# Split of a 1024-column subtraction between VectorE and GpSimd: by halves of each step, or by whole steps, in the attention of a four-layer backbone

## The chip, the cores and the metric

One core of one Trainium2 chip. The metric is the device time of one execution in microseconds, the median of three runs. The kernel is one program of four layers and about 82,000 instructions.

## The reference, cut to what matters

Four layers with the token mixers MLA, GQA, windowed GQA with a sink (SWA), and MLA again. 256 context tokens read only themselves. 1024 latent tokens read 512 cached context keys and their own 1024 keys (in SWA only those up to 128 tokens away). There are 16 heads, and the arithmetic is f32.

```python
def attend(qb):
    s = jnp.einsum('bqhgd,bkhd->bhgqk', qb, k) * scale
    if sink is not None:
        sb = jnp.broadcast_to(sink.reshape(...), s.shape[:-1] + (1,))
        p = jax.nn.softmax(jnp.concatenate([s, sb], axis=-1), axis=-1)[..., :-1]
    else:
        p = jax.nn.softmax(s, axis=-1)
    return jnp.einsum('bhgqk,bkhd->bqhgd', p.astype(v.dtype), v)
```

## The kernel before, in words

**Numbers in two halves.** TensorE multiplies f16. Every f32 factor is kept as a pair hi + lo of f16 tiles, with hi the rounded value and lo the rest. For the probabilities this is done inside attention: ScalarE computes the exponential of the scores twice, once as f32 (`p_f`, L2309) and once as f16 (`p_hi`, L2316), and `p_lo = p_f - p_hi` is a subtraction of two tiles in SBUF, written as f16.

**Steps.** Each attention stage goes over 8 pairs of heads. A head has 13 steps in MLA and GQA: steps 0 to 5 are the key tiles of queries 0 to 511 (unit 0), steps 6 to 11 those of queries 512 to 1023 (unit 1), each with 1024 columns of scores, and step 12 the context queries (unit 2) with 512 columns. In SWA a head has 9 steps: per unit two of 1024 columns, one of 896 and one of 512, and then one of 512. At step p each engine does, in its own fixed order:

- TensorE (PE): the scores of step p (L2233), which wait until `p_hi` of step p-2 is done as the two score banks alternate; up to three entries of a list (below), two of them between and behind the score matmuls; then the product with V of step p-3 (L2207 to L2212), which waits for both halves of `p_lo`.
- ScalarE (ACT): a row copy where the list has one (`q_slots`, L2082, in SWA also `exp_sink`), `p_f`, the evacuation of a finished unit (`o_den`, L2292), `p_hi`. `p_f` has three buffers, `p_hi` and `p_lo` four.
- VectorE (DVE): the first entry of the list, `p_lo` of step p-1, the second entry, a reciprocal, further entries.
- GpSimd (POOL): for SWA `add_sink`; `norm` (`o_normed`, L2398) one step after a unit's evacuation, that is at steps 9, 2 and 3 in MLA and GQA; its part of `p_lo`; after steps of `out_step`, or at the end of the second head, `split_out` (L1973, L1975), which splits the gated output into hi and lo.

**Who does `p_lo`.** Of each step, DVE subtracts columns 0 to cols/2 (L2357, semaphore `s_pl`), and POOL, after DVE, the other half (L2421, semaphore `s_pp`). `wait_lo` waits for both.

**The list.** The maximum of each query over all keys is found one head ahead: an entry `max` is one matmul of PE into one of three banks (L1996), and one `TENSOR_REDUCE` of DVE out of it (L2052, 26 per head in MLA and GQA, 18 in SWA). The last `max` of a unit is followed on DVE by two small operations (L2059, and L2067 or L2064) that make `neg_max`. An entry `turn(u)` is PE's transposition of that (L2021), which waits for `neg_max`, and ACT's copy of it into a row beside the queries (L2082); the first scores of unit u wait for the copy. The entry `ada` computes a part of the next layer's modulation. `own[j]` and `ahead[j]` say which entries are issued at step j, for the head itself and for the next one. `a_`, `b_`, `c_` are the `max` entries of units 0, 1, 2. The next entry for a bank waits on PE until the entry three before it has been taken (`wait_bank`).

Of the kernel before, what the change touches and what calls it, by code (L numbers as in the profile page):

```python
# [64 lines left out]
def above_zero(value):  # L65

    return not isinstance(value, int) or value > 0
# [19 lines left out]
class Program:  # L87
# [1593 lines left out]
    def attention(self, kind, Q, K, ada_layer, nxt, make_values, v_home=None, o_home=None):  # L1681
# [6 lines left out]
        mla, swa = kind == 0, kind == 2  # L1688
# [54 lines left out]
        NS = len(steps)  # L1743
# [18 lines left out]
        a_, b_, c_ = maxima_of(0), maxima_of(1), maxima_of(2)  # L1762
        turn = lambda u: ("turn", u)
# [3 lines left out]

        mod = [("ada",)] if ada else []
        if swa:
            own = [b_[5:7] + c_[:1], b_[7:] + c_[1:], [turn(1)], [turn(2)], [], [], [], [], []]  # L1770
            ahead = [[], [], [], a_[:2], a_[2:4], a_[4:6], a_[6:] + b_[:1], b_[1:3] + mod, [turn(0)] + b_[3:5]]
        else:
            own = [b_[6:9], b_[9:11] + c_[:1], b_[11:] + c_[1:], [turn(1)], [turn(2)]] + [[]] * 8
            ahead = [[]] * 4 + [a_[:2], a_[2:4], a_[4:6], a_[6:8], a_[8:10], a_[10:], b_[:3], mod + b_[3:4],
                                [turn(0)] + b_[4:6]]
        order = [e for step in ahead for e in step] + [e for step in own for e in step]
        NE = len(order)
        NM = NE - 6 - ada
# [24 lines left out]
        def items(b, j, last):  # L1803

            if last and b == 1:
                return [n for n in at_step[b][j] if stream[b][n][0] == 0 and stream[b][n][1][0] != "out"]
            return at_step[b][j]
# [6 lines left out]
        P2 = 2 * NS  # L1814
        NB = HEADS // 2
# [3 lines left out]
        def slot(i, p):  # L1819

            return (i * P2 + p) % 4

        def wait_lo(eng, i, p):

            eng.wait_ge(s_pl.h, s_pl.base + i * P2 + p + 1)
            eng.wait_ge(s_pp.h, s_pp.base + i * P2 + p + 1)

        s_pp = S("p_lo_pool")
        s_ld = [S(f"head_landed{b}") for b in range(2)]
# [2 lines left out]
        s_row, s_sc, s_p32, s_ph, s_pl, s_av = (S("ones_beside_v"), S("scores"), S("p_f32"), S("p_hi"), S("p_lo"), S("pv"))  # L1832
# [25 lines left out]
        def pairs_of_heads(eng, body):  # L1858

            for i in range(NB):  # L1860
                body(i, i == 0, i == NB - 1)

        def load_v(sp, h, kv, b):
            src = self.VS[at(h if mla else kv)].rearrange("a p s t c -> (a p) s t c")
            sp.dma_start(V[:, b, :, HD:2 * HD], src[:, 0]).then_inc(s_lv[b].h, 16)
            sp.dma_start(V[:, b, :, 0:HD], src[:, 1]).then_inc(s_lv[b].h, 16)
# [238 lines left out]
            act.preload_act_table_set(ORDER_SET)  # L2105

        before = [n for n, (d, e) in enumerate(stream[1]) if d == 1]
        at_tile = [3, 3, 4, 5, 5, 6, 7, 7, 8, 8, 9, 9, 10, 10, 10, 10, 10] if swa else [3 + k * 2 // 5 for k in range(NE)]
        make_values(dict(n=len(before), at_tile=lambda k: at_tile[k], load_v=lambda sp: load_v(sp, 0, 0, 0),
                         emit=lambda pe, k: emit_entry(pe, -1, 1, before[k]),  # L2110
                         take=lambda dve, k: take_entry(dve, -1, 1, before[k]),
# [9 lines left out]
        p32 = sb("p_f32", [P, 3, 1024], F32)  # L2121
        ph = sb("p_hi", [P, 4, 1024], F16)
        pl = sb("p_lo", [P, 4, 1024], F16)
# [10 lines left out]
        with nc.Block() as block:  # L2134
# [186 lines left out]
            @block.vector  # L2321
            def _(dve):

                def inverse(i, p, first):

                    e = p - LAG - 1
                    if e < 0 and first:
                        return
                    q = e % P2
                    u = steps[q % NS][0]  # L2330
                    if q % NS != last_of[u]:
                        return
                    un = 3 * (q // NS) + u - (6 if e < 0 else 0)
                    b = q // NS
                    nt = units[u][1] // P
                    dve.wait_ge(s_ev.h, s_ev.base + i * 6 + un + 1)
                    den = o_raw[:, un % 2, 0:nt, HD]
                    if swa:
                        dve.wait_ge(s_den.h, s_den.base + i * 6 + un + 1)
                    dve.reciprocal(rd[:, un % 2, 0:nt], den).then_inc(s_rd.h, 1)  # L2340

                def body(i, first, last):
                    for p in range(P2 + (LAG + 1 if last else 0)):
                        b = p // NS
                        found = items(b, p % NS, last) if p < P2 else []
                        for k in found[:1]:
                            take_entry(dve, i, b, k)
                        if p <= P2 and not (first and p == 0):

                            q = (p - 1) % P2  # L2350
                            cols = steps[q % NS][2]
                            g = i * P2 + p - 1
                            dve.wait_ge(s_ph.h, s_ph.base + g + 1)

                            if above_zero(g - 3):
                                dve.wait_ge(s_av.h, s_av.base + g - 3)
                            dve.tensor_tensor(pl[:, g % 4, 0:cols // 2], p32[:, g % 3, 0:cols // 2], ph[:, g % 4, 0:cols // 2],  # L2357
                                              ALU.subtract).then_inc(s_pl.h, 1)
                        for k in found[1:2]:
                            take_entry(dve, i, b, k)  # L2360
                        inverse(i, p, first)
                        for k in found[2:]:
                            take_entry(dve, i, b, k)
                        if last and NS <= p < P2 and out_step[1].get(p % NS) == 0:
                            gate_out(dve, MB[0], NB - 1, 0)
                    if first:
                        self.next_lo(dve, nx)
                pairs_of_heads(dve, body)
                if ada:
                    dve.wait_ge(s_me.h, s_me.base + HEADS * NE + 1)  # L2370
                    take_ada(dve, MB[1], KD - 1)
                    dve.wait_ge(s_at.h, s_at.base + KD)

                    dve.scalar_tensor_tensor(A[:, KD:2 * KD, :], A[:, KD:2 * KD, :], 1.0,
                                             self.norm_g(ada_layer).unsqueeze(2).to_broadcast([P, KD, 2]),
                                             ALU.add, ALU.mult).then_inc(s_fin.h, 1)
                gate_out(dve, MB[0], NB - 1, 1)
                gate_out(dve, MB[1], NB - 1, 2)

            @block.gpsimd  # L2380
            def _(pool):
# [31 lines left out]
                def p_lo(i, p):  # L2413

                    g = i * P2 + p
                    cols = steps[p % NS][2]
                    pool.wait_ge(s_ph.h, s_ph.base + g + 1)
                    pool.wait_ge(s_pl.h, s_pl.base + g + 1)
                    if above_zero(g - 3):
                        pool.wait_ge(s_av.h, s_av.base + g - 3)  # L2420
                    pool.tensor_tensor(pl[:, g % 4, cols // 2:cols], p32[:, g % 3, cols // 2:cols], ph[:, g % 4, cols // 2:cols],  # L2421
                                       ALU.subtract).then_inc(s_pp.h, 1)

                def body(i, first, last):
                    for b in range(2):
                        for j in range(NS):
                            for u in range(3):
                                done = last_of[u] + LAG
                                un = 3 * b + u - 3 * (done // NS)
                                if done % NS == j and (i or un >= 0):  # L2430
                                    add_sink(i, un)
                                un = 3 * b + u - 3 * ((done + 1) // NS)
                                if (done + 1) % NS == j and (i or un >= 0):
                                    norm(i, un)
                            p_lo(i, b * NS + j)
                            if b == 0 and not first and j in out_step[0]:
                                split_out(pool, i - 1, out_step[0][j])
                        if b == 1:
                            split_out(pool, i, 0)
                    if last:  # L2440
                        for un in (4, 5):
                            add_sink(i, un)
                            norm(i, un)
                        split_out(pool, i, 1)
                        split_out(pool, i, 2)
# [9 lines left out]
            if not mla:  # L2455
                s_lq[b].done(32 * len(range(b, HEADS, 3)))
        G_ = HEADS * NS
        for s in (s_sc, s_p32, s_ph, s_pl, s_pp, s_av):
            s.done(G_)
        s_row.done(1); s_nz.done(1); s_me.done(HEADS * NE); s_red.done(HEADS * NM)  # L2460
        s_m4.done(6 * HEADS)
        for s in (s_neg, s_mr, s_ev, s_rd, s_on):
# [230 lines left out]
```

## Time and profile before

| | us |
|---|---|
| median of 3 runs | 3618.99 (3616.58 to 3622.91) |
| profiled execution, its own time | 3618.99 |
| its span, first to last instruction | 3617.2 |
| PE busy | 3456.4 (96%) |
| DVE busy | 2400.3 (66%) |
| ACT busy | 2155.9 (60%) |
| POOL busy | 1272.3 (35%) |

The four attention stages lie at 401 to 926 (MLA), 1337 to 1805 (GQA), 2199 to 2525 (SWA) and 2984 to 3494 us (MLA) of the span. Between them are projections and output matmuls, which have no `p_lo`. The profile's records of consecutive DVE instructions overlap by some 0.08 us, so that the sum of a group's durations is above the busy time of its stretch.

### The profile page before, as it was taken

Reading aid. Unit: us, or ns where it says so; the run is one execution under the profiler, and the core shown is the slowest. Engines: PE = TensorE matmul, PEld = TensorE weight load, DVE = VectorE, ACT = ScalarE, POOL = GpSimd, SP = SyncE. Lnnn points to the kernel's source line nnn. Section 1 sums busy time; section 2 is a strip of 40 time slices with the busy share of each in tenths; the row PEclk is TensorE's granted clock in tenths of the full one; section 3 lists DMA queues with packets and bytes.
Section 4 is the critical chain, followed back from the end, with each engine's and each line's share of the span. In section 5 each row is a group of like instructions: output and inputs, shape, how many; then the busy total and the mean of one; then the engine's idle time right before and its main releaser. Section 6 shows DMA issues by size and latency. Waiting matters only on the chain. (4 is left out here: it accounts for less than half of the span.)

```text
span 3617.2 us, 82216 instructions
## 1 busy us (share of the span) xinstructions
PE 3456.4 (96%) x33644; PEld 2060.7 (57%) x33644; DVE 2400.3 (66%) x3920; ACT 2155.9 (60%) x2859; POOL 1272.3 (35%) x1315
## 2 busy tenths in 40 slices
PE   6999999999999989999999998999999999999998
PEld 3554566666555556666645556666455446666654
DVE  6426688888466639999846517887553458888854
ACT  5424687887434438888823226887343338888861
POOL 0000255555230016666612003666120005555542
PEclk9999999999999999999999999999999999999999
DMA  6127523332112443333111335442112482222211
GB/s 256 52 86 218 158 69 78 82 82 65 68 36 59 130 122 74 82 75 74 43 73 52 96 115 131 109 113 69 69 46 69 134 224 56 56 56 60 53 50 59
DMA packets 373333, 325.50 MB, mean 90 GB/s; under 512 B 246272, under 2 KB 294080, under 8 KB 371424
## 3 DMA queue, kind: packets, MB, share of 16 engines
q1 hardware_dynamic: 372960, 320.24, 32.5%
q8 instruction: 269, 4.41, 0.5%
q14 instruction: 104, 0.85, 0.1%
HBM read 228.94 MB, written 91.23 MB: 89 GB/s over the span
## 5 line engine op out<-in xcount | busy, mean ns | idle before, releaser
L2421 POOL TENSOR_TENSOR p_lo<-p_f,p_hi 128x512 f16<-128x512 f32 (+2 forms) x768 | 836.3, 1089 | 725.2 <-DVE p_lo L2357 402.2
L2233 PE MATMUL bank<-q_slots,k_slots 96*128 96x512 f16 (+7 forms) x3968 | 1047.0, 365 | 30.3 <-PEq L1436 16.2
L798 PE MATMUL bank<-H_hilo,w_hilo 128*128 128x512 f16 (+1 forms) x5760 | 1044.7, 344 | 13.9 <-DVE w_hilo L1048 9.3
L2052 DVE TENSOR_REDUCE max_parts<-bank 128x1 f32<-128x512 f32 (+2 forms) x1536 | 959.9, 646 | 111.0 <-PE bank L1996 97.1
L2309 ACT ACTIVATE p_f<-bank 128x1024 f32<-128x1024 f32 (+2 forms) x768 | 743.5, 968 | 260.5 <-PE bank L2233 246.4
L798 PEld LDWEIGHTS bank<-H_hilo,w_hilo 128*128 128x128 f16 x5760 | 563.4, 98 | 495.0 <-DVE w_hilo L1048 10.3
L2316 ACT ACTIVATE p_hi<-bank 128x1024 f16<-128x1024 f32 (+2 forms) x768 | 743.6, 968 | 0.0
L2357 DVE TENSOR_TENSOR p_lo<-p_f,p_hi 128x512 f16<-128x512 f32 (+2 forms) x768 | 578.6, 753 | 155.4 <-ACT p_hi L2316 149.2
L1996 PE MATMUL bank<-k_slots,q_slots 96*128 96x512 f16 (+4 forms) x1536 | 561.8, 368 | 23.4 <-DVE max_parts L2052 13.1
L2233 PEld LDWEIGHTS bank<-q_slots,k_slots 96*128 96x128 f16 (+2 forms) x3968 | 345.0, 98 | 294.1 <-issue 49.4
L1012 ACT ACTIVATE z_ring<-bank 128x512 f32<-128x512 f32 (+1 forms) x192 | 87.5, 528 | 429.4 <-PE bank L798 416.1
L2207 PE MATMUL bank<-cq_hilo,p_hi 128*128 128x65 f16 x3200 | 333.5, 192 | 2.8 <-POOL p_lo L2421 1.6
L2212 PE MATMUL bank<-cq_hilo,p_lo 128*128 128x65 f16 x3200 | 333.5, 194 | 0.0
L2210 PE MATMUL bank<-cq_hilo,p_hi 128*128 128x64 f16 x3200 | 332.5, 192 | 0.0
L2207 PEld LDWEIGHTS bank<-cq_hilo,p_hi 128*128 128x128 f16 x3200 | 296.5, 98 | 47.9 <-issue 3.1
L2210 PEld LDWEIGHTS bank<-cq_hilo,p_hi 128*128 128x128 f16 x3200 | 293.9, 97 | 45.1
L2212 PEld LDWEIGHTS bank<-cq_hilo,p_lo 128*128 128x128 f16 x3200 | 292.8, 96 | 0.0
L2207 PE MATMUL bank<-v_lo_hi_one,p_hi 128*128 128x65 f16 x2528 | 266.8, 192 | 18.5 <-POOL p_lo L2421 11.0
L2212 PE MATMUL bank<-v_lo_hi_one,p_lo 128*128 128x65 f16 x2528 | 267.4, 194 | 0.0
L2210 PE MATMUL bank<-v_lo_hi_one,p_hi 128*128 128x64 f16 x2528 | 267.0, 192 | 0.0
L2207 PEld LDWEIGHTS bank<-v_lo_hi_one,p_hi 128*128 128x128 f16 x2528 | 235.0, 98 | 48.3 <-issue 16.4
L1996 PEld LDWEIGHTS bank<-k_slots,q_slots 96*128 96x128 f16 (+1 forms) x1536 | 151.3, 99 | 187.2 <-DVE max_parts L2052 50.3
(205 smaller groups left out, 4004.0 us busy)
## 6 DMA issues: line engine op xcount, KB each, us to landing
ada_w<-in_w_ada SPq DMA_DIRECT2D x48, 768.0 KB, 6.4
gate<-z_ring SPq DMA_DIRECT2D x32, 640.0 KB, 3.3
gate_rows<-gate SPq DMA_DIRECT2D x32, 640.0 KB, 4.0
q_slots<-q_mla SPq DMA_DIRECT2D x64, 240.0 KB, 3.3
k_mla<-H_hilo SPq DMA_DIRECT2D x64, 224.0 KB, 3.2
k_slots<-k_mla SPq DMA_DIRECT2D x64, 224.0 KB, 4.6
cq_hilo<-v_scratch SPq DMA_DIRECT2D x64, 224.0 KB, 4.2
v_lo_hi_one<-v_scratch SPq DMA_DIRECT2D x64, 224.0 KB, 4.2
```

The lines of the kernel that those rows point to most:

```text
L798: ins = pe.matmul(dst, lhs(a, k), rhs(b, k), start=(k == 0 and n == 0), stop=(k == nk - 1 and n == 2))
L1012: ins = act.activation(zs(t)[:, t0:t0 + n], Z[t % 2][c], ACT.Silu if "gate" in g else ACT.Copy, scale=1.0 / W_SCALE)
L1996: ins = pe.matmul(mb[:, 0:nk], Q[0:kk, q_slot(hd, hb), 0, q0:q0 + P], K[0:kk, k_slot(hd, hb), 0, k0:k0 + nk], start=True, stop=True, skip_ ...
L2052: found = dve.tensor_reduce(mx[:, o, t, c:c + 1], mb[:, 0:nk], AX.X, ALU.max)
L2207: pe.matmul(o, ph[:, slot(i, p), sel], V[:, b, kt, HD:VC], start=fresh, stop=False, skip_group_check=True)
L2210: pe.matmul(o[:, 0:HD], ph[:, slot(i, p), sel], V[:, b, kt, 0:HD], start=False, stop=False, skip_group_check=True)
L2212: ins = pe.matmul(o, pl[:, slot(i, p), sel], V[:, b, kt, HD:VC], start=False, stop=True, skip_group_check=True)
L2233: scored = pe.matmul(dst, lhs, rhs, start=(m == 0), stop=(m == len(ops) - 1), skip_group_check=swa)
L2309: act.activation(p32[:, g % 3, 0:cols], src, ACT.Exp, scale=scale).then_inc(s_p32.h, 1)
L2316: act.activation(ph[:, slot(i, p), 0:cols], src, ACT.Exp, scale=scale).then_inc(s_ph.h, 1)
L2357: dve.tensor_tensor(pl[:, g % 4, 0:cols // 2], p32[:, g % 3, 0:cols // 2], ph[:, g % 4, 0:cols // 2], ALU.subtract).then_inc(s_pl.h, 1)
L2421: pool.tensor_tensor(pl[:, g % 4, cols // 2:cols], p32[:, g % 3, cols // 2:cols], ph[:, g % 4, cols // 2:cols], ALU.subtract).then_inc(s_p ...
```

## The change

`p_lo` is no longer split within a step. In MLA and GQA steps 2, 5, 8 and 11 of each head are subtracted whole by POOL (which no longer waits for DVE), and the other nine whole by DVE. In SWA DVE does all nine whole. `wait_lo` waits for the one semaphore of the engine that does the step. Entries of the list move: most `max` entries of unit 1 that were at steps 9 to 12 of the head before or at steps 0 to 2 come one place later, and `turn(2)` now precedes `turn(1)`: `turn(1)` goes from step 3 to 4 in MLA and GQA, and from 2 to 3 in SWA. The other lines follow from these (counts of semaphores, one entry fewer ahead of the first head).

```diff
         if swa:
-            own = [b_[5:7] + c_[:1], b_[7:] + c_[1:], [turn(1)], [turn(2)], [], [], [], [], []]
-            ahead = [[], [], [], a_[:2], a_[2:4], a_[4:6], a_[6:] + b_[:1], b_[1:3] + mod, [turn(0)] + b_[3:5]]
+            own = [b_[4:6] + c_[:1], c_[1:] + b_[6:7], [turn(2)] + b_[7:], [turn(1)], [], [], [], [], []]
+            ahead = [[], [], [], a_[:2], a_[2:4], a_[4:6], a_[6:], b_[:3], [turn(0)] + b_[3:4] + mod]
         else:
-            own = [b_[6:9], b_[9:11] + c_[:1], b_[11:] + c_[1:], [turn(1)], [turn(2)]] + [[]] * 8
-            ahead = [[]] * 4 + [a_[:2], a_[2:4], a_[4:6], a_[6:8], a_[8:10], a_[10:], b_[:3], mod + b_[3:4],
-                                [turn(0)] + b_[4:6]]
+            own = [b_[5:7] + c_[:1], c_[1:] + b_[7:9], b_[9:11], [turn(2)] + b_[11:], [turn(1)]] + [[]] * 8
+            ahead = [[]] * 4 + [a_[:2], a_[2:4], a_[4:6], a_[6:8], a_[8:10], a_[10:], b_[:2], mod + b_[2:3],
+                                [turn(0)] + b_[3:5]]
...
+        pooled = [] if swa else [2, 5, 8, 11]
+
+        def so_far(p, on_pool):
+
+            if p < 0:
+                return so_far(p + P2, on_pool) - so_far(P2 - 1, on_pool)
+            return sum(((q % NS) in pooled) == on_pool for q in range(p + 1))
+
         def wait_lo(eng, i, p):

-            eng.wait_ge(s_pl.h, s_pl.base + i * P2 + p + 1)
-            eng.wait_ge(s_pp.h, s_pp.base + i * P2 + p + 1)
+            on_pool = (p % P2) % NS in pooled
+            s = s_pp if on_pool else s_pl
+            eng.wait_ge(s.h, s.base + i * so_far(P2 - 1, on_pool) + so_far(p, on_pool))
...
-                        if p <= P2 and not (first and p == 0):
+                        if p <= P2 and not (first and p == 0) and (p - 1) % P2 % NS not in pooled:
...
-                            dve.tensor_tensor(pl[:, g % 4, 0:cols // 2], p32[:, g % 3, 0:cols // 2], ph[:, g % 4, 0:cols // 2],
+                            dve.tensor_tensor(pl[:, g % 4, 0:cols], p32[:, g % 3, 0:cols], ph[:, g % 4, 0:cols],
                                               ALU.subtract).then_inc(s_pl.h, 1)
...
                     pool.wait_ge(s_ph.h, s_ph.base + g + 1)
-                    pool.wait_ge(s_pl.h, s_pl.base + g + 1)
                     if above_zero(g - 3):
                         pool.wait_ge(s_av.h, s_av.base + g - 3)
-                    pool.tensor_tensor(pl[:, g % 4, cols // 2:cols], p32[:, g % 3, cols // 2:cols], ph[:, g % 4, cols // 2:cols],
+                    pool.tensor_tensor(pl[:, g % 4, 0:cols], p32[:, g % 3, 0:cols], ph[:, g % 4, 0:cols],
                                        ALU.subtract).then_inc(s_pp.h, 1)
...
-                            p_lo(i, b * NS + j)
+                            if j in pooled:
+                                p_lo(i, b * NS + j)
```

## Rows read from the trace of the kernel before

**Rows 1.** Busy us and instructions of each engine in the four attention stages.
```profile
core 0: us, PE busy (x) PEld busy (x) DVE busy (x) ACT busy (x) POOL busy (x), PEclk, DMA share, GB/s
401.00:926.00 525.00, 522.95 (x6778) 328.26 (x6776) 422.50 (x784) 425.18 (x511) 295.06 (x294) 1.00 0.32 75
1337.00:1805.00 468.00, 449.66 (x6366) 286.69 (x6364) 424.76 (x785) 419.76 (x512) 303.21 (x294) 0.99 0.32 76
2199.00:2525.00 326.00, 302.54 (x4480) 217.64 (x4478) 271.26 (x596) 272.69 (x431) 214.76 (x275) 1.00 0.46 108
2984.00:3494.00 510.00, 507.27 (x6625) 320.47 (x6624) 416.32 (x769) 425.80 (x512) 295.59 (x295) 1.00 0.26 53
```

**Rows 2.** GQA, 1337 to 1805 us, groups by line: count, busy us, mean ns, idle before.
```profile
L2421 POOL TENSOR_TENSOR p_lo<-p_f,p_hi 128x512 f16<-128x512 f32 x191 | 220.6, 1155 | 145.6 <-DVE p_lo L2357 95.1 <-issue 33.7 <-ACT p_hi L2316 9.5
L2357 DVE TENSOR_TENSOR p_lo<-p_f,p_hi 128x512 f16<-128x512 f32 x192 | 162.6, 847 | 31.8 <-ACT p_hi L2316 29.5 <-PE bank L2212 2.3
L2421 POOL TENSOR_TENSOR p_lo<-p_f,p_hi 128x256 f16<-128x256 f32 x15 | 10.0, 669 | 18.5 <-PE bank L2212 8.1 <-issue 6.3 <-ACT p_hi L2316 4.1
L2357 DVE TENSOR_TENSOR p_lo<-p_f,p_hi 128x256 f16<-128x256 f32 x15 | 6.2, 414 | 0.0
L2059 DVE TENSOR_REDUCE bank<-max_parts 128x4 f32<-128x12 f32 x31 | 5.4, 174 | 3.6 <-DVE max_parts L2052 0.5
```

**Rows 3.** DVE groups elsewhere whose forms bracket a 1024-column subtraction.
```profile
L1048 DVE SCALAR_TENSOR_TENSOR w_hilo<-w_f,w_hilo 128x1024 f16<-128x1024 f32 x56 | 68.5, 1224 | 256.7 <-ACT w_hilo L967 256.2
L1071 DVE TENSOR_TENSOR hilo_out<-rope_out,hilo_out 128x1280 f16<-128x1280 f32 x20 | 28.9, 1487 | 0.7 <-ACT hilo_out L990 0.7
```

**Rows 4.** GQA, 1523 to 1537 us, DVE in order of time, then POOL.
```profile
1524.91 1.87 DVE L2052 TENSOR_REDUCE max_parts<-bank 128x1 f32<-128x512 f32 x3
1533.29 1.56 DVE L2357 TENSOR_TENSOR p_lo<-p_f,p_hi 128x512 f16<-128x512 f32 x1
...
1533.14 1.15 POOL L2421 TENSOR_TENSOR p_lo<-p_f,p_hi 128x512 f16<-128x512 f32 x1
```

**Rows 5.** SWA, 2199 to 2525 us, DVE groups by line.
```profile
L2357 DVE TENSOR_TENSOR p_lo<-p_f,p_hi 128x512 f16<-128x512 f32 x64 | 51.6, 807 | 4.7 <-ACT p_hi L2316 4.7
L2357 DVE TENSOR_TENSOR p_lo<-p_f,p_hi 128x256 f16<-128x256 f32 x47 | 24.3, 517 | 1.0 <-ACT p_hi L2316 1.0
L2357 DVE TENSOR_TENSOR p_lo<-p_f,p_hi 128x448 f16<-128x448 f32 x32 | 21.8, 681 | 22.7 <-ACT p_hi L2316 22.7
L2340 DVE RECIPROCAL recip_den<-o_den 128x4 f32<-128x4 f32 x31 | 5.5, 176 | 8.0 <-POOL o_den L2411 8.0
L2059 DVE TENSOR_REDUCE bank<-max_parts 128x4 f32<-128x8 f32 x31 | 5.3, 170 | 3.2
```

**Rows 6.** First MLA stage, 401 to 926 us, DVE groups by line.
```profile
L2357 DVE TENSOR_TENSOR p_lo<-p_f,p_hi 128x512 f16<-128x512 f32 x192 | 148.0, 771 | 43.8 <-ACT p_hi L2316 41.8
```

**Rows 7.** Waits of PE's weight loads and matmuls in GQA: us, times, longest.
```profile
PE bank L1996 <- DVE neg_max L2067: 4.5, 7, 0.6
PE bank L2021 <- DVE neg_max L2067: 4.4, 15, 0.8
...
PEld bank L1996 <- DVE max_parts L2052: 21.6, 40, 2.3
```

**Rows 8.** SWA, one head, 2308 to 2310 us: PE, then ACT.
```profile
2310.03 0.19 PE L2207 MATMUL bank<-v_lo_hi_one,p_hi 128*128 128x65 f16 x1 [0.94 <-POOL p_lo L2421]
...
2306.95 1.03 ACT L2316 ACTIVATE p_hi<-bank 128x1024 f16<-128x1024 f32 x1
2308.01 0.58 ACT L2082 ACTIVATE q_slots<-bank 1x512 f16<-1x512 f16 x1
2308.82 0.90 ACT L2309 ACTIVATE p_f<-bank 128x896 f32<-128x896 f32 x1
2309.62 0.27 ACT L2292 ACTIVATE o_den<-bank 128x130 f32<-128x130 f32 x1
```

More of the change, by code:

```diff
@@ L2107, in attention @@
         before = [n for n, (d, e) in enumerate(stream[1]) if d == 1]
-        at_tile = [3, 3, 4, 5, 5, 6, 7, 7, 8, 8, 9, 9, 10, 10, 10, 10, 10] if swa else [3 + k * 2 // 5 for k in range(NE)]
+        at_tile = [3, 3, 4, 5, 5, 6, 7, 7, 8, 8, 9, 9, 10, 10, 10, 10] if swa else [3 + k * 2 // 5 for k in range(NE)]
         make_values(dict(n=len(before), at_tile=lambda k: at_tile[k], load_v=lambda sp: load_v(sp, 0, 0, 0),
@@ L2457, in attention @@
         G_ = HEADS * NS
-        for s in (s_sc, s_p32, s_ph, s_pl, s_pp, s_av):
+        for s in (s_sc, s_p32, s_ph, s_av):
             s.done(G_)
+        s_pl.done(NB * so_far(P2 - 1, False))
+        s_pp.done(NB * so_far(P2 - 1, True))
         s_row.done(1); s_nz.done(1); s_me.done(HEADS * NE); s_red.done(HEADS * NM)
```

## The prediction

> **What bounds the kernel now.** I read the table of stages first [rows 1]. TensorE is busy for 523.0 of 525 us in the first MLA stage and for 507.3 of 510 in the second: those stages end when PE ends, and nothing that DVE or POOL does can shorten them by more than 2.1 + 2.7 us. In GQA PE is busy for 449.7 of 468, in SWA for 302.5 of 326. So the change can gain at most 18.3 + 23.5 + 4.8 = 47 us. The granted clock is 0.99 to 1.00 in all four and plays no part. The second thing to see in [rows 1] is how near the others are: in GQA DVE is busy for 424.8 of 468 (91%), ACT for 90%. POOL, at 303.2, has the most room. Next the groups by line: in GQA the 512-column `p_lo` of DVE takes 847 ns on average, of POOL 1155 [rows 2]. In the waits of PE, what holds the `max` matmuls in GQA is DVE: 21.6 us of the weight loads' waits are for `max_parts`, 8.9 us of the matmuls' for `neg_max` [rows 7]. PE's idle time in GQA is thus DVE being late with a bank or a maximum, and the question is whether DVE gets less to do or more.
>
> **What a whole subtraction costs on DVE.** No 1024-column `p_lo` is in the trace. The 256-column one takes 414 ns where nothing disturbs it [rows 2] and a 1280-column subtraction of the same types 1487 ns [rows 3], which is 1.048 ns a column: 682 ns for 512, 615 for 448, 1085 for 896, 1219 for 1024. The 1024-column group of another operation has 1224 [rows 3]. I take 1.22 us; the bounds are so near that they add nothing to the range. Three reduces of 0.678 us in sequence take 1.87 us [rows 4], so records overlap by 0.08 us.
>
> **What POOL's part does to DVE.** Against 682 ns undisturbed, DVE's `p_lo` takes 847 in GQA [rows 2], 771 in MLA [rows 6], 807 in SWA [rows 5]. The extra is 0.165 x 192 = 31.7 us in GQA, 0.089 x 192 = 17.1 in MLA; in SWA (0.125 x 64) + (0.103 x 47) + (0.066 x 32) = 14.9. [Rows 4] show its form: POOL started a `p_lo` at 1533.14 and ended it at 1534.29, DVE started one at 1533.29 and took 1.56 us, 0.56 beyond POOL's end: it stood still until POOL was through, then ran. The Trainium skill, "SBUF — State Buffer", section "Who interferes with whom", says just this: a DVE instruction with two SBUF inputs and a GpSimd instruction that reads SBUF exclude one another, each for its whole length, and which started first decides. The trace agrees (0.56 us after POOL's end). That rule speaks against the change in one respect, taken up as a rival.
>
> **GQA.** DVE loses 162.6 + 6.2 = 168.8 us of `p_lo` records and gets 8 x 16 = 128 of 1.22 and 16 of 0.68: 167.1. With 64 records fewer, 64 x 0.08 = 5.1 us of overlap go too. Busy time without any disturbance: 424.8 - 168.8 + 167.1 + 5.1 = 428.2. With today's 31.7 of disturbance it is 459.9. DVE also stands still before the small operations behind a unit's last `max`: 3.6 us for 31 of them [rows 2], so 5.6 for the stage's 48. That makes 465.5 of today's 468. Giving four steps to POOL whole is no relief, as nine whole ones cost what thirteen halves cost. POOL itself goes from 303.2 to 303.2 - 230.6 + 64 x 2.13 = 209 (2.13 us from 1155 and 669 ns for 512 and 256 columns), and its latency is covered: a step's product with V comes three steps of 468 / 208 = 2.25 us behind its scores. What disturbance remains is open. Below, zero: POOL has a third less work, and DVE's whole steps may miss it; above, double, 63 us, as each instruction that blocks is twice as long. POOL's `p_lo` of step 2 is queued behind `norm` of unit 1, which waits for DVE's reciprocal of the same step, so it runs into the time of DVE's `p_lo` of step 3: one such collision a head is certain enough. I take today's 31.7. On top, DVE keeps some of its 31.8 us of waits before `p_lo` [rows 2]. ACT, for which it waits, depends on DVE in turn, so much of it shrinks once DVE is the latest: I keep a third, 11 us. The sum is 465.5 + 11 = 476.5, that is +8.5 us. Undisturbed, 428.2 + 5.6 = 434 is below PE's 449.7, and the stage could fall to PE's floor, -18; with the double, 476.5 + 31.7 = 508, +40.
>
> **SWA.** Here POOL's halves all come to DVE. It loses 51.6 + 24.3 + 21.8 = 97.7 us [rows 5] and gets 64 x 1.22 + 32 x 1.085 + 47 x 0.682 = 144.9: 271.3 + 47.2 = 318.5 busy of 326, still holding no disturbance. The stops before the small operations (3.2 us for 31 in [rows 5], 5.0 for 48) make 323.5. Disturbance: between 0 and today's 14.9; POOL's work falls from 214.8 to 77 us but what is left is met by DVE operations twice as long; I take half, 7.5. Other waits of DVE are 28.4 us for `p_hi` and 8.0 for POOL's sink sum [rows 5]; I keep a quarter, 9. The sum is 323.5 + 7.5 + 9 = 340, +14 us. Bounds: 323.5, -2, if DVE never waits; if it keeps all of the 55 us that it idles today, 318.5 + 55 = 373, +47. This stage is the surest part: DVE becomes the engine with the most work, 318.5 against PE's 302.5.
>
> **MLA.** By the same sum DVE has 422.5 - 154.2 + 167.1 + 5.1 = 440.5 us (148.0 of [rows 6] and 6.2 for its 256-column group as in GQA), with 17.1 of disturbance and 5.6 of stops 463 of 525. PE is the bound, and 62 us in which DVE has nothing to do are the cover: 0. If the cover were gone, as in GQA, it would cost what GQA's PE idles, 18 us a stage. I allow 0 to +5 each.
>
> **The moved entries.** They cost nothing in count: the same 26 or 18 `max` per head, only later. Step 10 goes from three to two, steps 2 and 3 get `max` entries, where DVE has no `p_lo` at one of the two following turns. In GQA, PE's transpositions wait for `neg_max` 15 times, 4.4 us in all [rows 7]; a later `turn(1)` would take this away, but the last `max` of unit 1 comes a step later as well: -4.4 to +4.4, taken as 0. In SWA, `turn(1)` moves from 2 to 3, the step before its first use. [Rows 8] show what is there now: `p_hi` ends at 2307.98, the row copy of 0.58 and `p_f` of 0.90 follow, `o_den` ends at 2309.89, and PE's next product with V, which needs that bank, starts at 2310.03 after 0.94 us of idle (the profile names POOL, which ended at about the same time). With `turn(2)` there, whose copy is shorter (256 columns), 0.2 us a head may be gained, 3 us; against it `neg_max` of unit 1 now comes behind a 1.22 us `p_lo` and its own reduce, about 2 us after that `p_hi`, and PE stops inside the scores of step 3, before the product with V could start. Taken as 0, bounds -3 and +8. The entry fewer ahead of the first head (one per stage) and the single semaphore in `wait_lo` remove or add no work on an engine. SyncE's loads wait on scores and products as before and shift with them.
>
> **Sum.** 3619.0 (the profiled execution, span 3617.2 and 1.8 around it, is also the median of the three) + 8.5 + 14 + 0 = 3641.5, said as 3642.
>
> **Rivals.**
> 1. *DVE sets the pace in GQA and SWA* (forecast): 3642, own range 3628 to 3658. Chance 0.45.
> 2. *The longer lock.* Once DVE is more than a step late, POOL's 2.13 us instruction starts before DVE's subtraction of the step before, and DVE stands still behind it with two reduces queued, for whose banks PE waits. The rule of "SBUF — State Buffer" named above would have it so, and the 1.56 us record is one small case. For: DVE starts late in GQA. Against: PE's three banks keep DVE from falling far behind. It decides once it costs over 1 us a head. GQA +40, SWA +14: 3673. Chance 0.17.
> 3. *SWA keeps its idle time*, as DVE is now last and waits for `p_hi` in the same places. For: 22.7 us of the wait is at one form [rows 5], a pattern of the order. Against: ACT has 53 us of room. SWA +47, GQA +8.5: 3675. Chance 0.08.
> 4. *No change.* DVE's 465.5 fits in 468, and SWA's 323.5 in 326, the waits give way: 3619. Chance 0.16.
> 5. *Faster.* DVE and POOL no longer meet: the disturbance of 31.7 us in GQA falls under 15, DVE has under 450, PE's waits on `max_parts` go and the stage falls by up to 18 to PE's floor, while SWA holds: 3601 to 3611. Place: GQA; it decides from 7 us on. For: the two no longer share each step. Against: the collision behind `norm`, and `split_out` as before. Chance 0.14.
>
> **How the numbers follow.** Below 0.2%, some 7 us, a measurement of this kernel can't tell a change from none. Faster is rival 5, 0.14; same is rival 4, 0.16; slower is 1, 2 and 3, 0.70. The time is that of rival 1. The range of 3606 to 3682 takes in the others but half of rival 5 and the outer parts of 2 and 3.
>
> **What the profile of the changed kernel would show.** DVE's 1024-column `p_lo` at 1.22 us when alone, and above 1.3 on average in GQA. DVE busy for over 95% of the SWA stage and over 94% of GQA. GQA near 476 us, SWA near 340, MLA unchanged within 3. PE's waits in SWA mostly for DVE. Wrong I would be if DVE's mean for that form in GQA is below 1.26 and PE's waits for `max_parts` shrink, or if SWA stays at 326 with DVE at 97%, which would mean that the order now wastes time which a busier DVE can use.

## The result and the profile after

The changed kernel takes 3684.4 us (3682.6 to 3686.3, 4 runs) against 3617.8 (3612.3 to 3622.9, 4 runs): ratio 1.0184, 95% interval 1.0167 to 1.0202. It is slower by 67 us, where +23 were forecast, and 2 us outside the range. Its profiled execution took 3671.0 (span 3669.2), 13 us less than the median; why is said below, it belongs to the cause.

The table of stages after, which answers to [rows 1] (us of the span, busy us and count of each engine, granted clock of TensorE, DMA share, GB/s):

```profile
403.00:934.00 531.00, 525.72 (x6788) 327.91 (x6787) 455.43 (x721) 427.10 (x512) 212.63 (x152) 1.00 0.32 74
1340.00:1819.00 479.00, 449.04 (x6384) 285.40 (x6383) 452.76 (x721) 424.56 (x512) 220.58 (x152) 0.99 0.31 74
2210.00:2571.00 361.00, 314.59 (x4476) 223.39 (x4475) 323.42 (x596) 274.58 (x430) 95.71 (x133) 0.97 0.42 98
3029.00:3546.00 517.00, 510.48 (x6628) 319.60 (x6626) 450.21 (x706) 427.29 (x512) 212.68 (x152) 1.00 0.25 52
```

From the start of the first `p_f` to the end of the last, the stages grew by 5.8 us (MLA), 11.2 (GQA), 35.5 (SWA) and 6.5 (MLA), 59 together; the stretches between them got 7 us shorter, and 52 is the whole difference of the spans. Two thirds of the loss is SWA. DVE's busy time there is 323.4, against 318.5 + 7.5 in the sum, but of 361 us that is 90%, not over 95%: DVE has gaps, so the sum of its work is not what makes the stage long. What PE waits for in SWA (us, times, longest), and then in GQA, the answer to [rows 7]:

```profile
PE bank L2030 <- DVE neg_max L2073: 27.6, 16, 2.0
PE bank L2005 <- DVE max_parts L2061: 15.6, 17, 2.5
PE bank L2005 <- DVE neg_max L2073: 1.1, 7, 0.2
...
PE bank L2030 <- DVE neg_max L2076: 16.2, 16, 1.3
PE bank L2005 <- DVE max_parts L2061: 10.8, 27, 2.7
```

L2030 is the transposition of a `turn` (L2021 before). It stood at 4.4 us in GQA [rows 7] and under 1 in SWA; now PE waits there once in every head, 16 times. One head of SWA in order of time shows how (PE, then DVE, start and length in us):

```profile
2492.52 0.39 PE L2242 MATMUL bank<-q_slots,k_slots 128*128 128x256 f16 x2
2492.75 0.22 PE L2246 MATMUL bank<-const_f 128*128 128x128 f16 x1
2494.73 0.38 PE L2030 MATMUL bank<-const_f,neg_max 128*128 128x128 f16 x4 [1.76 <-DVE neg_max L2073]
2494.95 0.38 PE L2242 MATMUL bank<-q_slots,k_slots 128*128 128x256 f16 x2
...
2491.81 0.68 DVE L2061 TENSOR_REDUCE max_parts<-bank 128x1 f32<-128x512 f32 x1
2492.50 1.23 DVE L2366 TENSOR_TENSOR p_lo<-p_f,p_hi 128x1024 f16<-128x1024 f32 x1
2493.64 0.42 DVE L2061 TENSOR_REDUCE max_parts<-bank 128x1 f32<-128x256 f32 x1
2494.16 0.17 DVE L2068 TENSOR_REDUCE bank<-max_parts 128x4 f32<-128x8 f32 x1
2494.36 0.22 DVE L2073 TENSOR_SCALAR neg_max<-bank,sink_raw 128x4 f16<-128x4 f32 x1
```

PE has done the first scores of step 3 at 2492.97 and comes to `turn(1)`. The last `max` of unit 1 is now an entry of step 2, and DVE takes it (2493.64) behind a whole `p_lo` of 1.23 us, which itself could only start when `p_hi` of step 1 was there (2492.46). `neg_max` is ready at 2494.58, 2.1 us after that `p_hi`, and the scores of step 3, a product with V and ACT all queue behind PE's 1.76 us stop.

**The clock.** SWA shows a granted clock of 0.97 where before it was 1.00. Stretches of the stage, the first two between the drops, then three drops:

```profile
2290.00:2335.00 45.00, 39.48 (x580) 28.35 (x577) 41.74 (x79) 34.92 (x56) 13.17 (x19) 1.00 0.49 112
2340.00:2356.00 16.00, 13.14 (x202) 9.99 (x200) 14.78 (x29) 12.31 (x22) 4.75 (x7) 1.00 0.32 59
2356.00:2360.00 4.00, 4.00 (x43) 2.40 (x40) 3.17 (x7) 2.13 (x5) 0.77 (x2) 0.57 0.63 201
2380.00:2384.00 4.00, 4.00 (x44) 2.53 (x41) 2.97 (x6) 1.76 (x5) 1.22 (x2) 0.58 0.97 238
2404.00:2408.00 4.00, 4.00 (x44) 2.39 (x41) 2.74 (x6) 2.00 (x4) 0.74 (x3) 0.59 0.56 192
```

In the 4 us from 2356, 2380 and 2404 TensorE has mostly half its clock (1.2 for 2.4 GHz). Each time PE had just stood for 1.8 to 2.0 us before a `turn(1)` (until 2354.7, 2379.1 and 2402.6). Stops of the same length in other pairs had no drop behind them; why, no run shows. A pair of heads takes 44.4 us without such a drop and 47.9 with two. The profiled execution has six in this stage. The same SWA code is in two of the experiments below, whose profiles have twelve and fourteen: the stage is 371 and 374 us there, at a granted clock of 0.94 and 0.93. Without drops the three would lie within 2 us of one another, at some 350 (an estimate, 1.7 us taken off for each drop). The four timed executions have a mean clock of 0.983 to 0.984, the profiled one 0.987: some eight drops more, which would fit the 13 us between them.

Of the other rows: DVE's 1024-column `p_lo` takes 1399 ns in GQA, 1217 in SWA, 1311 in the first MLA stage; POOL's 2213 in GQA.

```profile
L2366 DVE TENSOR_TENSOR p_lo<-p_f,p_hi 128x1024 f16<-128x1024 f32 x128 | 179.0, 1399 | 12.3 <-ACT p_hi L2325 9.4 <-PE bank L2221 2.9
L2429 POOL TENSOR_TENSOR p_lo<-p_f,p_hi 128x1024 f16<-128x1024 f32 x64 | 141.7, 2213 | 155.6 <-ACT p_hi L2325 155.6
```

### The profile page after: what moved, and what is told of

Same layout as the page of the kernel before. It is cut to its first block and busy times, and to the rows that moved or that the text cites. A ratio compares the mean times of both kernels' runs of the same rounds, so it can differ in the third digit from the quotient of the medians.

```text
span 3669.2 us, 80042 instructions
## 1 busy us (share of the span) xinstructions
PE 3471.0 (95%) x33644; PEld 2061.8 (56%) x33644; DVE 2547.2 (69%) x3728; ACT 2166.3 (59%) x2859; POOL 904.4 (25%) x739
## 5 line engine op out<-in xcount | busy, mean ns | idle before, releaser
L2366 DVE TENSOR_TENSOR p_lo<-p_f,p_hi 128x1024 f16<-128x1024 f32 (+2 forms) x576 | 712.7, 1237 | 63.3 <-ACT p_hi L2325 60.1
L2429 POOL TENSOR_TENSOR p_lo<-p_f,p_hi 128x1024 f16<-128x1024 f32 x192 | 414.3, 2158 | 549.8 <-ACT p_hi L2325 549.8
L2219 PEld LDWEIGHTS bank<-cq_hilo,p_hi 128*128 128x128 f16 x3200 | 294.3, 97 | 47.9 <-issue 0.3
```

Of the source, the lines that this page charges most:

```text
L2219: pe.matmul(o[:, 0:HD], ph[:, slot(i, p), sel], V[:, b, kt, 0:HD], start=False, stop=False, skip_group_check=True)
L2366: dve.tensor_tensor(pl[:, g % 4, 0:cols], p32[:, g % 3, 0:cols], ph[:, g % 4, 0:cols], ALU.subtract).then_inc(s_pl.h, 1)
L2429: pool.tensor_tensor(pl[:, g % 4, 0:cols], p32[:, g % 3, 0:cols], ph[:, g % 4, 0:cols], ALU.subtract).then_inc(s_pp.h, 1)
```

## The experiments

Two theories were open. **A**: the moved list costs the time, as `turn(1)` comes too soon behind the last `max`. **B**: VectorE's added work, and its standing still while POOL reads, cost it. (From the run without POOL's reads on, the expectations use the letters each for a pair of its own.) As the four stages run one after another, each run gives four measurements. Stage lengths (first to last `p_f`, us), and in brackets a pair of heads in the steady part. Each ratio is to executions of the kernel before that were taken beside that run, with a median of 3614 to 3618 us:

| kernel | MLA | GQA | SWA | MLA | ratio to before (95%) |
|---|---|---|---|---|---|
| before | 525.1 (66.15) | 467.7 (58.6) | 325.9 (41.1) | 509.7 (64.36) | |
| changed | 530.9 (66.89) | 478.9 (59.9) | 361.4 (44.4, 47.9) | 516.2 (65.03) | 1.0184 |
| whole steps, old list | 538.2 (67.87) | 518.6 (65.6) | 347.4 (43.8) | 523.4 (66.00) | 1.0273 (1.0257 to 1.0288) |
| halves, moved list | 538.7 (68.00) | 477.2 (59.4) | 348.3 (44.2) | 524.3 (66.17) | 1.0158 (1.0138 to 1.0178) |
| last `max` earlier | 531.1 (66.87) | 479.1 (59.9) | 346.2 (43.7) | 516.5 (65.00) | 1.0117 (1.0102 to 1.0132) |
| POOL reads nothing | 526.9 (66.41) | 467.0 (58.4) | 371.0 (47.7) | 512.4 (64.60) | 1.0111 (1.0086 to 1.0135) |
| `turn(1)` at step 5 | 526.4 (66.13) | 476.5 (59.9) | 331.1 (41.7) | 512.1 (64.70) | 1.0052 (1.0037 to 1.0068) |
| POOL at 1, 4, 7, 10 | 525.6 (66.33) | 474.3 (59.5) | 334.0 (42.0) | 518.9 (65.69) | 1.0050 (1.0035 to 1.0065) |
| `norm` behind | 531.5 (66.89) | 469.0 (58.5) | 373.5 (47.7) | 516.2 (65.03) | 1.0163 (1.0148 to 1.0178) |
| mended | 526.4 (66.13) | 466.2 (58.3) | 326.2 (41.1) | 512.6 (64.70) | 1.0008 (0.9999 to 1.0017) |
| mended, `o_den` first | 526.4 (66.13) | 465.0 (58.3) | 326.1 (41.1) | 512.9 (64.70) | 1.0011 (1.0003 to 1.0020) |

**Each part of the change alone.** First, whole steps with the old list (the lines of `own`; those of `ahead` go back with them):

```diff
-            own = [b_[4:6] + c_[:1], c_[1:] + b_[6:7], [turn(2)] + b_[7:], [turn(1)], ...
+            own = [b_[5:7] + c_[:1], b_[7:] + c_[1:], [turn(1)], [turn(2)], ...
-            own = [b_[5:7] + c_[:1], c_[1:] + b_[7:9], b_[9:11], [turn(2)] + b_[11:], [turn(1)]] + ...
+            own = [b_[6:9], b_[9:11] + c_[:1], b_[11:] + c_[1:], [turn(1)], [turn(2)]] + ...
```

> The changed kernel with the list of entries as it was: whole steps for one engine, turn(1) before turn(2), the last max of unit 1 a full step ahead of its turn. Theory A (the moved list costs the time: PE stands 16 times 1.7 us in SWA and 16 times 1.0 us in GQA before turn(1) for neg_max): SWA falls from 361 to about 335, GQA from 479 to 468 or less, MLA from 531 to 526, total 3620 to 3640. Theory B (VectorE's added work and the longer lock cost it): SWA stays at 355 to 361, GQA at 479, total 3670 to 3685.

3712.4 us, slower than with the whole change, and the first MLA stage is at 538.2 where theory A had 526. Theory A alone is refuted. In GQA the whole steps cost 51 us with this list, and PE waits where it never waited for long before:

```profile
PE bank L2005 <- DVE max_parts L2061: 52.9, 45, 2.1
PE bank L2030 <- DVE neg_max L2076: 6.5, 15, 0.8
```

Its DVE group in GQA:

```profile
L2366 DVE TENSOR_TENSOR p_lo<-p_f,p_hi 128x1024 f16<-128x1024 f32 x128 | 204.4, 1598 | 25.0 <-ACT p_hi L2325 24.6 <-PE bank L2221 0.4
```

The mean of 1598 ns is 379 above the undisturbed 1219: 48.5 us of standing still, in place of 31.7 before. In SWA, where POOL has no `p_lo`, the whole steps cost 21.5 us, and PE waits for `neg_max` before a next `max`, a wait that was 1.7 us in all before:

```profile
PE bank L2005 <- DVE neg_max L2073: 14.3, 15, 1.1
```

The waits of PE in this SWA stage add up to 38 us, against 45 in the changed kernel, but all except one (2.5 us) are of 1.1 us or less, and the clock drops once, just after the one of 2.5.

Second, the moved list with halves: the first hunk of the change alone.

```diff
-            own = [b_[6:9], b_[9:11] + c_[:1], b_[11:] + c_[1:], [turn(1)], [turn(2)]] + ...
+            own = [b_[5:7] + c_[:1], c_[1:] + b_[7:9], b_[9:11], [turn(2)] + b_[11:], [turn(1)]] + ...
```

> The kernel before with only the list moved: every step still split in halves. Theory A: SWA 350 or more, GQA 475 or more, total 3650 to 3680, with PE waiting for neg_max before turn(1). Theory B: the stages as before, 326 and 468, total 3615 to 3625.

3672.5 us: the list alone costs some 57 us (ratio 1.0158), in all four stages. Theory B alone is refuted too. PE's waits in GQA and, below, in SWA:

```profile
PE bank L2021 <- DVE neg_max L2067: 26.7, 16, 2.0
...
PE bank L2021 <- DVE neg_max L2064: 25.3, 16, 2.5
```

So both parts cost, and together less than their sum, in MLA 0.7 us a pair for 1.7 + 1.9. In SWA it is 3.3 (a pair without a drop) for 2.7 + 3.1, and in the 3.1 of this run stands one drop of the clock in every pair, behind a stop of 1.84 us; at 1.7 us a drop, the list itself is worth some 1.4 (an estimate). In MLA and GQA the list that is wrong for halves is the better one for whole steps (GQA 478.9 against 518.6 with the old one). A likely reason, read from the lists and not tried by itself: it takes `max` entries from where DVE has a whole `p_lo`, and with step 2 on POOL, DVE has no subtraction ahead of the last `max` at step 3. In SWA, where DVE does every step, it is the worse one with either split: on top of whole steps it adds 14.0 us (347.4 to 361.4), some 5 by the order and the rest by five more drops of the clock.

**The distance between last `max` and `turn(1)`.**

```diff
-            own = [b_[4:6] + c_[:1], c_[1:] + b_[6:7], [turn(2)] + b_[7:], [turn(1)], ...
+            own = [b_[4:6] + c_[:1], c_[1:] + b_[6:], [turn(2)], [turn(1)], ...
-            own = [b_[5:7] + c_[:1], c_[1:] + b_[7:9], b_[9:11], [turn(2)] + b_[11:], [turn(1)]] + ...
+            own = [b_[5:7] + c_[:1], c_[1:] + b_[7:9], b_[9:], [turn(2)], [turn(1)]] + ...
```

> The changed kernel with one thing mended in the list: the last max of unit 1 is issued a step earlier (step 1 in SWA, step 2 in MLA and GQA), turn(2) and turn(1) stay where the change put them. Theory A in its narrow form (the distance from the last max to turn(1) is what costs): the wait for neg_max goes, SWA about 340, GQA about 470, total 3625 to 3645. Theory B: 3670 to 3685.

3656.5 us, between the ranges of the two theories. In SWA it works: 361.4 to 346.2, the waits of PE for `neg_max` before a `turn` fall from 27.6 to 8.8 us, and the clock drops once where it dropped six times, which is more than half of the 15 us (stage line of this kernel):

```profile
2211.00:2557.00 346.00, 311.69 (x4480) 217.07 (x4478) 318.72 (x597) 274.29 (x430) 95.69 (x133) 0.99 0.43 102
```

In MLA and GQA it does nothing, not a tenth of a us a pair. The same kernel's trace at this place in GQA (POOL, then DVE):

```profile
1501.89 0.61 POOL L2407 TENSOR_TENSOR o_normed<-o_den,recip_den 128x256 f32<-128x256 f32 x1 [7.23 <-PE bank L2221]
1502.46 2.13 POOL L2429 TENSOR_TENSOR p_lo<-p_f,p_hi 128x1024 f16<-128x1024 f32 x1
...
1499.86 1.21 DVE L2366 TENSOR_TENSOR p_lo<-p_f,p_hi 128x1024 f16<-128x1024 f32 x1
1501.68 0.66 DVE L2061 TENSOR_REDUCE max_parts<-bank 128x1 f32<-128x512 f32 x1
1502.64 0.16 DVE L2076 TENSOR_SCALAR neg_max<-bank 128x4 f16<-128x4 f32 x1
1503.20 2.47 DVE L2366 TENSOR_TENSOR p_lo<-p_f,p_hi 128x1024 f16<-128x1024 f32 x1 [0.32 <-ACT p_hi L2325]
```

DVE takes the last `max` at 1501.68, still behind a whole `p_lo` and another reduce, and `neg_max` is there at 1502.80: PE stood 1.02 us for it. Just behind that lies a second delay. POOL's `norm`, which follows DVE's reciprocal, ran first, its `p_lo` of step 2 came behind it and ended at 1504.59, and DVE's `p_lo` of step 3 took 2.47 us, 1.08 beyond that end. This is the collision that the prediction named.

**POOL without its reads.**

```diff
-                    pool.tensor_tensor(pl[:, g % 4, 0:cols], p32[:, g % 3, 0:cols], ph[:, g % 4, 0:cols],
-                                       ALU.subtract).then_inc(s_pp.h, 1)
+                    pool.memset(pl[:, g % 4, 0:cols], 0.0).then_inc(s_pp.h, 1)
```

> The changed kernel with POOL's four whole subtractions a head in MLA and GQA replaced by a memset of the same tile: p_lo is zero for those steps, and POOL reads nothing there. Theory A (the 2.13 us subtraction of POOL blocks VectorE's reads, above all that of step 2 into that of step 3): VectorE's 1024-column p_lo falls from 1405 ns in GQA to under 1300, the 1.0 us wait before turn(1) goes, GQA falls from 479 to 460 to 468, MLA from 531 to 527, SWA stays. Theory B (VectorE's own work, 1.22 us before each pair of reduces, is what PE waits for): GQA stays at 475 to 479 and MLA at 530.

3657.0 us; GQA 467.0 (forecast 460 to 468), MLA 526.9 and 512.4. DVE's mean in GQA falls to 1234 ns, nearly the undisturbed 1219:

```profile
L2366 DVE TENSOR_TENSOR p_lo<-p_f,p_hi 128x1024 f16<-128x1024 f32 x128 | 158.0, 1234 | 13.4 <-ACT p_hi L2325 10.4 <-PE bank L2221 3.0
```

A wait of PE in the same stage:

```profile
PE bank L2030 <- DVE neg_max L2076: 16.1, 16, 1.3
```

So POOL's subtractions cost 11.9 us in GQA and 4 in each MLA stage. A memset is also shorter (0.95 us), but PE hardly waits for POOL in any of these runs, and the traces tell the two apart for DVE: in this run 15 of DVE's 1024-column subtractions in GQA ran while a memset did, and took 1225 ns on average; in the changed kernel 31 ran into a subtraction of POOL, and took 1803. Here the expectation missed: the wait before `turn(1)` in GQA did not go. It comes from DVE's own queue, and 16 us of it do not stop the stage from being as short as before: PE's other waits are 5 us where they were 12, and its busy time is 5 us lower, which no run explains.

**`norm` behind the subtraction at step 2**, everything else as in the changed kernel:

```diff
+                            if j == 2 and j in pooled:
+                                p_lo(i, b * NS + j)
                             for u in range(3):
                                 done = last_of[u] + LAG
...
-                            if j in pooled:
+                            if j in pooled and j != 2:
                                 p_lo(i, b * NS + j)
```

> The changed kernel with one thing mended on POOL: at step 2 of a head its subtraction goes ahead of the norm of unit 1, which held it back by 0.6 to 1 us into the time of VectorE's subtraction of step 3. Theory A: VectorE's 2.47 us record at step 3 goes, and with it the waits of PE behind it: GQA 479 to 465 to 472, MLA 531 to 528 to 530, total 3655 to 3672. Theory B: all stages stay within 2 us, total 3680 to 3687.

GQA 469.0, as theory A said: this one order on POOL is worth 9.9 of the 11.9 us. MLA did not move, against the expectation, and with SWA at 373.5 the total, 3674.0, missed too. Which of POOL's reads costs MLA its 4 us was not isolated.

**`turn(1)` a step later**, and in SWA two of nine steps to POOL with the old list:

```diff
-            own = [b_[5:7] + c_[:1], c_[1:] + b_[7:9], b_[9:11], [turn(2)] + b_[11:], [turn(1)]] + [[]] * 8
-            ahead = [[]] * 4 + [a_[:2], ..., a_[10:], b_[:2], mod + b_[2:3], [turn(0)] + b_[3:5]]
+            own = [b_[4:6] + c_[:1], c_[1:] + b_[6:8], b_[8:10], [turn(2)] + b_[10:], [], [turn(1)]] + [[]] * 7
+            ahead = [[]] * 5 + [a_[:2], ..., a_[10:], mod + b_[:1], [turn(0)] + b_[1:4]]
-        pooled = [] if swa else [2, 5, 8, 11]
+        pooled = [1, 5] if swa else [2, 5, 8, 11]
```

> The changed kernel with, in MLA and GQA, turn(1) at step 5 instead of 4, and all entries of the next head a step later; in SWA the list of before, and steps 1 and 5 of each head given whole to POOL. Theory A (turn(1) follows the last max too closely): the wait for neg_max in MLA and GQA goes, GQA 462 to 468, MLA 526; in SWA, with the work of VectorE eased by 2.4 us a head, 318 to 328 instead of 347 with all on VectorE and that list. Theory B: GQA stays at 479; SWA stays above 340, because the waits for banks come from the length of one subtraction and not from the sum.

MLA is back at 526.4 and 512.1. DVE's mean in the first stage is still 1322 ns (1311 in the changed kernel), so it is disturbed as before, but with a step more before `turn(1)` PE no longer waits for it there. In GQA the wait is gone too, but the stage stays at 476.5, against a forecast of 462 to 468: PE now waits 26.4 us for banks, about as long as it had waited for both together. SWA falls to 331.1 (forecast 318 to 328, so it missed by 3), from 347.4 with the same list and no step on POOL: relieving DVE of two steps a head gives 16 us back. DVE's own work was the cost there, and not by filling it, as it was busy for 315 of 347 us in that run: it delays single results, and PE's 14.3 us of waits for `neg_max` before a `max` are gone.

**POOL at steps 1, 4, 7 and 10** (against the run above; in SWA the list is now that of the run with the last `max` earlier):

```diff
-        pooled = [1, 5] if swa else [2, 5, 8, 11]
+        pooled = [1, 5] if swa else [1, 4, 7, 10]
```

> As the run with turn(1) at step 5, but POOL has steps 1, 4, 7 and 10 of each head instead of 2, 5, 8 and 11, so none stands behind the norm of unit 1; in SWA POOL has steps 1 and 5, with the list of the change, its last max a step earlier. Theory A: VectorE's p_lo in GQA has no 2.4 us case at step 3, GQA 460 to 466, MLA 525 to 526; SWA 325 to 335. Theory B: as the other, GQA 475 or more, SWA 340 or more.

GQA 474.3 and SWA 334.0: the first 8 us above its forecast range, the second inside. DVE's mean in GQA falls to 1283 ns (96 records of the steady pairs), without the gain that `norm` behind brought, and the second MLA stage gets worse (518.9). Fewer collisions alone are not enough; why stays open.

**Both mendings together, SWA as before.** The list of `turn(1)` at step 5, `norm` behind, and in SWA halves and the old list:

> MLA and GQA: whole steps 2, 5, 8 and 11 for POOL, turn(1) at step 5, POOL's norm behind its subtraction at step 2. SWA: exactly as before, halves and the old list. If the two mendings add up, as single causes would, GQA loses the 1.4 us a pair of the norm and the wait before turn(1): 57.5 to 58.5 us a pair against 58.6 before and 59.9 with the change; MLA 66.1 and 64.4 to 64.7; SWA 41.1 again, without lower clock. Total 3605 to 3620, so equal to the kernel before or faster by up to 8 us. If VectorE's own longer subtractions set GQA, it stays at 59 or more and the total at 3620 to 3630.

3618.2 us, ratio 1.0008 (0.9999 to 1.0017). GQA is 1.4 us shorter than before, the second MLA stage 3 us longer:

```profile
1335.00:1801.00 466.00, 447.25 (x6386) 287.46 (x6384) 438.14 (x722) 422.85 (x512) 234.21 (x152) 1.00 0.32 76
2192.00:2518.00 326.00, 302.09 (x4480) 217.61 (x4478) 271.03 (x596) 272.49 (x431) 215.25 (x275) 1.00 0.46 108
```

With these two mended in MLA and GQA and SWA left as it was, the loss is gone, but whole steps gain nothing either.

**The wait for `o_den` in SWA** ([rows 8]), on top of the mended kernel: ACT evacuates unit 2 ahead of the row copy.

```diff
+                            early = swa and p % NS == 2
+                            if early and (p >= LAG or not first):
+                                take_o(i, p)
                             for k in items(b, p % NS, last):
                                 copy_rows(act, i, b, k)
```

> As the run of the mended kernel, and in SWA at step 2 of each head ACT evacuates unit 2 (o_den) ahead of the row copy and p_f. In the kernel before, PE stood 0.9 us a head there for o_den. If that wait is on the path, SWA falls from 326 to 312 to 322; if ACT's own sequence sets that stretch, it stays at 324 to 327.

SWA stays at 326.1. The wait is gone from its place and stands at another, before the scores (L2246 in this kernel), for `p_hi`:

```profile
PE bank L2246 <- ACT p_hi L2331: 16.8, 31, 1.2
PE bank L2009 <- DVE neg_max L2077: 1.7, 7, 0.4
```

The expectation had this case as ACT's own sequence setting the stretch, and the moved wait agrees with it. No version was faster than the kernel before.

## Why the prediction was wrong

- **The price of a whole subtraction** (1.22 us on DVE, 2.13 on POOL): right, 1217 ns in SWA, 2129 to 2213 on POOL. The 896-column one was put at 1.085 us and took 1.211 in the changed kernel; the 4 us of difference are small.
- **GQA, +8.5**: measured +11.2, in the stated bounds, but not by the stated reason. The sum gave the rise to DVE being nearly full. The runs show the collision behind `norm`: with that order mended the stage is at 469.0, and with `turn(1)` moved as well at 466.2, so that whole steps as such cost GQA nothing. The text had seen this collision but gave it no term of its own. Disturbance was 0.180 x 128 = 23 us, not 31.7.
- **SWA, +14**: measured +35.5 in the profile, and by the other two profiles of this code 45 to 48. *The moved entries were taken as 0, with bounds of -3 and +8, under a clock that plays no part.* This is the step that failed. The text had the mechanism (`neg_max` some 2 us after `p_hi`, PE stopping inside the scores of step 3) and priced it at nothing, setting it against a wait of 0.94 us that was there before. PE stood 1.76 us or more in 15 of the 16 heads, 27.6 in all. On top of whole steps the moved list cost 14.0 us in the profile, and 24 to 26 in the two with more drops. Of that only some 5 are the order itself, inside the bounds; the rest is the clock. *DVE's added work* was mis-sized too: put at +14, it cost 21.5 alone, with the old list. The sum asked whether DVE had time enough in total. What PE waits for is one reduce behind one instruction of 1.22 us instead of 0.68.
- **The clock** was said to play no part. It was read from the trace of before, whose longest stop of PE in SWA was 1.3 us. With one stop of 1.76 us or more in every head it fell. Two drops cost a pair 3.4 us, so by estimate the six of the profile cost 10 us, and the twelve and fourteen of the other two 20 and 24.
- **MLA, 0 to +5 each**: +5.8 and +6.5, both above the bound. 62 us of spare time on DVE did not cover a delay at one place a head. With `turn(1)` a step later the stages are at 526.4 and 512.1.
- **Rivals**: the longer lock (3673) is a part of the truth in GQA, where POOL's subtractions cost 11.9 us, not the 31.5 more that it was given. The rule of the Trainium skill, "SBUF — State Buffer", section "Who interferes with whom", is borne out there: DVE's record ends 1.08 us after POOL's, and with POOL writing alone the disturbance is all but gone (1234 ns; 1225 for the 15 that ran beside a memset). SWA keeping its idle time (+47) comes nearest in size; but it named waits for `p_hi`, and those fell from 28.4 to 7.7 us, so that the size was met by luck.
- **No change, and faster**: neither came. *Faster* had a GQA stage falling towards PE's 449.7 us once the disturbance was under 15; with POOL reading nothing it was 2 us (1234 against 1219 ns, 128 times), and the stage took 467.0.
- **What would show it**: "PE's waits in SWA mostly for DVE" held, and so did "above 1.3 on average in GQA" (1.399). "DVE over 95% busy in SWA and 94% in GQA" held for GQA alone (452.8 of 479), and "MLA unchanged within 3" for neither stage.

## What to carry to other kernels

When engines work through fixed lists against each other, a sum of busy time shows only how short a stage could be if one engine were full. For each wait find the last producer, what stands ahead of it in its queue, and how long after the shared event it is ready; here the moved list alone cost 57 us and the doubled instructions alone 98, in MLA the two together less than either, and none of this stands in a sum of busy time. Splitting an operation by halves also shortens what anything behind it waits for, here from 1.22 us to 0.68 where nothing disturbs it. A long stop of PE can cost nearly its own length a second time (1.7 us for one of 1.76 to 2.0), if the clock falls with it; 38 us of waits in pieces of mostly 1.1 us or less, in the same stage with the old list, came with one drop.

## What the runs showed of the hardware that was not expected

Stops of TensorE of 1.76 to 2.03 us, once per head in an otherwise busy stage, went with drops to half the granted clock in some pairs of heads and not in others, in the same program: six drops in one profile, twelve and fourteen in two others. They make a stage of the same code 361, 371 or 374 us long. With stops of 0.55 us on average in the same place (8.8 us in 16) there was one drop, at a stop of 2.55 us elsewhere. What decides between a stop with a drop and one without is not shown.
